# A decoder block's convolution from two shifted copies of its input, with paired 64-column matmuls, and result rows moved by GpSimd's queue

### Which function is being tuned?

```python
proj = x @ w_in + b_in
q, k, v, g_attn, u_lru, g_lru, gate_logits = split(proj)
# branch A: rotary q, k; dilated attention, three groups; times silu(g_attn)
y_a = (attn * silu(g_attn)) @ w_attn_proj
# branch B
u = conv_b + sum(pad(u_lru)[:, j:j + S] * conv_w[j] for j in range(4))
r, i = sigmoid(block_diag(u, w_r) + b_r), sigmoid(block_diag(u, w_i) + b_i)
log_a = -8 * r * softplus(-lam)
h = scan(a=exp(log_a), b=sqrt(1 - exp(2 * log_a)) * i * u)
y_b = (h * silu(g_lru)) @ w_lru_proj
out = (sigmoid(gA) * y_a + sigmoid(gB) * y_b) @ w_out + b_out
x = layer_norm(alpha * x + out)
```

### What does the change do?

The diagonal matrices come from DRAM once (`TW`). A transfer by SyncE's queue copies each u tile, for each half of its channels, twice into `U2`: 64 partitions as they are, 64 shifted by one column. A matmul over those 128 partitions then makes two taps at once for 64 channels; four matmuls, each 64 columns wide on the weight side, make the tile. In the end stage's first eleven iterations VectorE evacuates the convolution in ScalarE's place. The tiles of branch B in the main stage lie 3.6 slots apart each, in place of pairs that are two slots apart, and the convolution comes four slots after u, not two. Space is found by five weight buffers for six (nine for ten in the end stage) and one buffer for the bias of v. Output rows are loaded and stored by GpSimd's queue, with six homes for four, and the last three blocks' rows are loaded, and x and bias added, in iterations 36 to 41.

```diff
-    _a = UNIT_AT[2] + 2 + 72 * (_t // 2) // 10 + 2 * (_t % 2)
-    R_U[_a], R_C[_a + 2], R_G[_a + 4], R_X[_a + 5] = _t, _t, _t, _t
+    _a = UNIT_AT[2] + 2 + 36 * _t // 10
+    R_U[_a], R_4[_a + 1], R_C[_a + 4], R_G[_a + 6], R_X[_a + 7] = _t, _t, _t, _t, _t
...
-NWA, NWB = 6, 10
+NWA, NWB = 5, 9
...
+            def taps(t):
+                sp.wait_ge(s_u, t + 1)
+                sp.wait_ge(s_ub, t + 1)
+                if t:
+                    sp.wait_ge(s_cv, t)
+                for g in range(2):
+                    u = Us[t % 2][64 * g:64 * g + 64, UO - 3:UO - 3 + 514]
+                    shifted = bass.AP(u.tensor, u.offset, [list(u.ap[0]), [1, 2], [1, 514]])
+                    sp.dma_start(out=U2[:, 516 * g:516 * g + 514], in_=shifted).then_inc(d_u4, 16)
...
             def conv(t):
                 dst = take("cv:%d" % t)
-                pe.wait_ge(s_u, t + 1)
-                pe.wait_ge(s_ub, t + 1)
-                pe.wait_ge(s_dg, 4 * (t // 4 if t < 32 else t - 24) + 4)
-                for tap in range(4):
-                    ins = pe.matmul(dst[:, 0:512], lhsT=DG[:, 128 * tap:128 * tap + 128], rhs=Us[t % 2][:, UO - 3 + tap:UO - 3 + tap + 512],
-                                    start=(tap == 0), stop=(tap == 3))
+                if t == 0:
+                    pe.wait_ge(d_tw, 16)
+                pe.wait_ge(d_u4, 32 * t + 32)
+                at = 256 * channel(t)
+                for q in range(2):
+                    for g in range(2):
+                        w = TW[:, at + 128 * q + 64 * g:at + 128 * q + 64 * g + 64]
+                        ins = pe.matmul(dst[64 * g:64 * g + 64, 0:512], lhsT=w, rhs=U2[:, 516 * g + 2 * q:516 * g + 2 * q + 512],
+                                        start=(q == 0), stop=(q == 1), skip_group_check=True)
                 ins.then_inc(s_cv, 1)
...
-                if 1 <= i < 33:
+                if LM < i < 33:
                     read_conv(t - 1)
...
-            def taps(g):
-                ch = g % 8
-                if g:
-                    dve.wait_ge(s_cv, 4 * g if g < 8 else 32 + g - 8)
-                for tap in range(4):
-                    dve.tensor_scalar(out=DG[:, 128 * tap:128 * tap + 128], in0=ident, scalar1=col(C_CW + ch * 4 + tap), scalar2=None,
-                                      op0=ALU.mult).then_inc(s_dg, 1)
+            def read_conv(t):
+                dve.wait_ge(s_cv, t + 1)
+                dve.wait_ge(s_gi, t - 1)
+                dve.wait_ge(s_ic, t - 1)
+                dve.tensor_scalar(out=Ct[t % 2], in0=bank("cv:%d" % t)[:, 0:512], scalar1=col(C_CB + channel(t)), scalar2=None,
+                                  op0=ALU.add).then_inc(s_c, 1)
...
+                if i == 36:
+                    pool.wait_ge(s_h, 64)
+                    pool.wait_ge(s_hg, 32)
+                    for b in (13, 14, 15):
+                        load_row(b)
...
+                if 39 <= i < 42:
+                    b = i - 26
+                    pool.wait_ge(d_row[home(b)], 16)
+                    pool.tensor_tensor(out=row[home(b)], in0=row[home(b)], in1=bcb[0], op=ALU.add).then_inc(s_xl, 1)
...
                     pool.tensor_tensor(out=row[home(b)], in0=row[home(b)], in1=bcb[2], op=ALU.add).then_inc(s_yo, 1)
+                    pool.wait_ge(s_yo, b + 1)
+                    store(b)
```

More of the change, by code:

```diff
@@ L16 @@
 GROUP = {1: 0, 4: 1, 16: 2}
-C_BIN, C_CW, C_CB, C_BR, C_BI, C_LAM, C_FLAG, C_ONE, C_MHALF, NCST = 0, 72, 104, 112, 120, 128, 136, 137, 138, 140
-D_HBIN, D_HBR, D_HBI, D_HSC, D_SC1, D_FBU, D_TMP, D_FBK, NCST2 = 0, 36, 44, 52, 60, 68, 76, 92, 104
-B_ID, B_ONES, B_HONES, NCB = 0, 128, 192, 256
+C_BIN, C_CB, C_BR, C_BI, C_LAM, C_FLAG, C_ONE, C_MHALF, NCST = 0, 72, 80, 88, 96, 104, 105, 106, 108
+D_HBIN, D_HBR, D_HBI, D_HSC, D_SC1, D_FBU, D_FBK, NCST2 = 0, 36, 44, 52, 60, 68, 76, 88
+B_ONES, B_HONES, NCB = 0, 64, 128
 def dil(u):
@@ L87 @@
     _key = (_slot[0], _slot[1])
-    if _key not in WLAST and _key != ("v", 1):
+    if _key not in WLAST and _key not in (("v", 1), ("q", 1)):
         WORDER.append(_key)
@@ L112 @@
     SIN_AT.setdefault(ROPE_AT[TABS[_e - NTAB][2]] + 3, []).append(_e)
-R_U, R_C, R_G, R_X, R_Q, R_S = {}, {}, {}, {}, {}, {}
+R_U, R_4, R_C, R_G, R_X, R_Q, R_S = {}, {}, {}, {}, {}, {}, {}
 for _t in range(32):
-    _a = UNIT_AT[2] + 2 + 72 * (_t // 2) // 10 + 2 * (_t % 2)
-    R_U[_a], R_C[_a + 2], R_G[_a + 4], R_X[_a + 5] = _t, _t, _t, _t
+    _a = UNIT_AT[2] + 2 + 36 * _t // 10
+    R_U[_a], R_4[_a + 1], R_C[_a + 4], R_G[_a + 6], R_X[_a + 7] = _t, _t, _t, _t, _t
     if _t % 2:
-        _q = next((n for n in (_a + 6, _a + 7) if n + 1 not in POINT), _a + 6)
-        R_Q[_q], R_S[_a + 8] = _t, _t
+        _q = next((n for n in (_a + 8, _a + 7) if n + 1 not in POINT), _a + 8)
+        R_Q[_q], R_S[_a + 9] = _t, _t
 assert max(R_U) < UNIT_AT[9]
@@ L133 @@
         else:
-            FIN_G[_at], FIN_R[_at + 2], FIN_W[_at + 2], FIN_B[_at + 3], FIN_M[_at + 5] = _f, _f, _f, _f, _f
+            FIN_G[_at], FIN_R[_at + 2], FIN_W[_at + 2], FIN_B[_at + 3], FIN_M[_at + 6] = _f, _f, _f, _f, _f
 for _d in (FIN_G, FIN_R, FIN_W, FIN_B, FIN_M):
@@ L219, in build @@
     bd_d = dt("bd", [128, 1024])
+    tw_d = dt("tw", [128, 2048])
     wap_d = dt("wap", [4, 128, 1024])
@@ L249, in build @@
         KQV = f32("KQV", 10240)
-        PPs = f32("PP", 3 * 512 + 512 + 256)
+        PPs = f32("PP", 3 * 512 + 512 + 128)
         knks = f32("knks", 1536)
@@ L256, in build @@
         BD = sb("BD", [128, 1024], BF16)[:]
-        DG = sb("DG", [128, 512], BF16)[:]
+        TW = sb("TW", [128, 2048], BF16)[:]
+        U2 = sb("U2", [128, 1032], BF16)[:]
         bf = lambda ap: ap.bitcast(BF16)
@@ L265, in build @@
         sg = PPs[:, 1536:2048]
-        vb = [PPs[:, 2048 + 128 * i:2048 + 128 * i + 128] for i in range(2)]
+        vb = PPs[:, 2048:2176]
         NKN, NT1, NT2 = 3, 3, 2
@@ L273, in build @@
         wa = [bf(wA[:, 512 * i:512 * i + 512]) for i in range(NWA)]
-        wb = [wa[i] for i in (3, 4, 5, 0, 1, 2)] + [bf(tabs[:, 512 * i:512 * i + 512]) for i in range(4)]
+        wb = [wa[i] for i in (3, 4, 0, 1, 2)] + [bf(tabs[:, 512 * i:512 * i + 512]) for i in range(4)]
         wu = [AGv[:, 3, 1024 * i:1024 * i + 1024] for i in range(2)]
@@ L292, in build @@
         bcb = [tabs[:, 2048:3072], ACC[:, 0:1024], ACC[:, 1024:2048]]
-        row = [ACC[:, 2048:3072], ACC[:, 3072:4096], QT[1].bitcast(F32), RR[:, 0:1024]]
-        home = lambda b: 3 if b == 15 else b % 3
+        row = [ACC[:, 2048:3072], ACC[:, 3072:4096], QT[1].bitcast(F32)] + [RR[:, 1024 * i:1024 * i + 1024] for i in range(3)]
+        home = lambda b: b % 3 if b < 13 else b - 10
         stats = [small[:, 24 * i:24 * i + 12] for i in range(2)]
@@ L358, in build @@
         d_v1 = sem("d_v1")
+        d_q1 = sem("d_q1")
+        d_u4 = sem("d_u4")
+        d_tw = sem("d_tw")
         d_wa = [sem("d_wa%d" % i) for i in range(NWA)]
@@ L363, in build @@
         d_sin = [sem("d_sin%d" % i) for i in range(NTAB)]
-        d_vb = [sem("d_vb%d" % i) for i in range(2)]
+        d_vb = sem("d_vb")
         d_ks = [sem("d_ks%d" % i) for i in range(NKN)]
@@ L372, in build @@
         d_bc = [sem("d_bc%d" % i) for i in range(3)]
-        d_row = [sem("d_row%d" % i) for i in range(4)]
-        d_y = [sem("d_y%d" % i) for i in range(4)]
+        d_row = [sem("d_row%d" % i) for i in range(6)]
+        d_y = [sem("d_y%d" % i) for i in range(6)]
         s_const = sem("s_const")
@@ L429, in build @@
         s_xb = sem("s_xb")
+        s_xl = sem("s_xl")
         s_ys = sem("s_ys")
@@ L484, in load_vb @@
                 at_b = 128 * (4 * GROUP[dil(u)] + u // 3)
-                if u >= 2:
-                    sp.wait_ge(s_vk, VS[u - 2])
-                sp.dma_start(out=vb[u % 2], in_=vb_d[:, at_b:at_b + 128]).then_inc(d_vb[u % 2], 16)
+                if u >= 1:
+                    sp.wait_ge(s_vk, VS[u - 1])
+                sp.dma_start(out=vb, in_=vb_d[:, at_b:at_b + 128]).then_inc(d_vb, 16)
             def load_cos(e):
@@ L534, in sp_program @@
                     swap(ROPE_OF[n], SLOTS[n][4])
+                if n in R_4:
+                    taps(R_4[n])
                 if n == 5:
@@ L541, in sp_program @@
                     load_sin(e)
-                for u in range(2, 12):
-                    if n == UNIT_AT[u] - 1:
+                for u in range(1, 12):
+                    if n == UNIT_AT[u]:
                         load_vb(u)
@@ L550, in sp_program @@
                     spread(FIN_B[n])
[L552 to L560, removed]
+            for i in range(32):
+                n = NS + i
+                taps(32 + i)
                 if n in FIN_W:
@@ L566, in sp_program @@
                     gather(FIN_G[n])
[L567 to L587, removed]
+                if i == 17:
+                    sp.wait_ge(s_fin, 16)
+                    sp.wait_ge(s_t1, N_ROPE)
+                    sp.wait_ge(s_t2, N_ROPE)
+                    sp.wait_ge(s_S, 96)
```

(80 more changed lines are left out.)

14 lines of the change are left out of this document (3 added, 11 removed).

### What did one profiled run look like?

How to read it: one execution, slowest core, us unless ns; L and a number is a source line. 1 busy time by engine, 2 the same in 40 slices (tenths; PEclk the granted TensorE clock), 3 DMA queues, 4 the chain that set the end, 5 groups by cost and what they waited for, 6 DMA issues and landing times.

```text
span 1165.2 us, 24826 instructions; the slowest of 8 cores (1153.5 to 1165.2 us)
## 1 busy us (share of the span) xinstructions
PE 1038.2 (89%) x7432; PEld 525.4 (45%) x7432; DVE 725.9 (62%) x1223; ACT 680.3 (58%) x892; POOL 534.3 (46%) x621
## 2 busy tenths in 40 slices
PE   4889999898897979999989977669999999999982
PEld 1456454445454444645556442224444444444430
DVE  1454477677556858667956555646566667786454
ACT  1216567687756758777434466846776666762221
POOL 5336445355333434444746643403343544556654
PEclk9899999899989999999999997979999999999997
DMA  9997352444323353324354346875974666464622
GB/s 152 205 204 162 79 112 79 90 125 109 76 62 81 85 110 118 96 75 101 109 137 145 96 71 99 126 129 102 223 125 77 115 130 118 106 127 121 140 80 106
DMA packets 88880, 134.13 MB, mean 115 GB/s; under 512 B 15024, under 2 KB 40880, under 8 KB 88752
## 3 DMA queue, kind: packets, MB, share of 16 engines
q0 software_dynamic: 36880, 60.11, 33.2%
q1 hardware_dynamic: 51872, 72.45, 20.4%
HBM read 168.76 MB, written 8.45 MB: 152 GB/s over the span
## 4 chain that ended last, share of the span: by engine, by line
PE 66%; DMA 12%; DVE 9%; issue 5%; ACT 4%; POOL 2%; DVEq 1%; SPq 0%; ACTq 0%; POOLq 0%
PE p L612 21%; PE p L750 13%; PE p L740 8%; PE p L817 5%; DMA s_ACC<-rd 5%; PE pSS L778 4%; PE p L696 3%; DMA s_knks<-s_knks 3%; DVE s_RR L1092 3%; PE p L808 3%; DMA s_XT<-xT 2%; PE p L660 2%; DVE s_RR L1086 2%; PE pSS L626 2%; DMA rd<-s_rc 2%
## 5 line engine op out<-in xcount | busy, mean ns | idle before, releaser
L750 PE MATMUL p<-s_XT,s_wA 128*128 128x512 bf16 (+1 forms) x1088 | 257.9, 386 | 30.6 <-DMA s_XT<-xT 20.8
L1283 POOL TENSOR_TENSOR s_t<-s_knks,s_tabs 128x512 f32<-128x512 bf16 x120 | 151.5, 1269 | 106.4 <-DMA s_knks<-s_knks 95.2
L1291 POOL TENSOR_SCALAR_AFFINE_SELECT s_PP<-s_PP 128x512 bf16<-128x512 bf16 x96 | 71.6, 745 | 276.5 <-ACT s_PP L845 276.4
L750 PEld LDWEIGHTS p<-s_XT,s_wA 128*128 128x128 bf16 x1088 | 100.3, 100 | 168.1 <-issue 70.3
L1001 DVE SCALAR_TENSOR_TENSOR s_t<-p,s_cst,s_tabs 128x512 f32<-128x512 f32 x120 | 86.7, 734 | 118.6 <-ACT s_knks L929 112.5
L929 ACT ACTIVATE s_knks<-p,s_cst 128x512 bf16<-128x512 f32 x120 | 80.2, 672 | 131.5 <-PE p L750 109.7
L612 PE MATMUL p<-s_XT,s_wA 128*128 128x512 bf16 x624 | 146.6, 389 | 7.8 <-DVE s_knks L1104 7.8
L740 PE MATMUL p<-s_wA,s_XT 128*128 128x128 bf16 x1952 | 132.0, 228 | 7.3 <-DVE s_t L1001 6.1
L740 PEld LDWEIGHTS p<-s_wA,s_XT 128*128 128x128 bf16 x1952 | 123.4, 125 | 26.3 <-issue 24.1
L1012 DVE TENSOR_TENSOR s_KQV<-s_t 128x512 bf16<-128x512 f32 x120 | 101.7, 847 | 43.8 <-POOL s_t L1283 42.9
L845 ACT ACTIVATE s_PP<-pSS 128x1024 bf16<-128x1024 f32 x96 | 99.5, 1037 | 35.1 <-PE pSS L640 34.3
(11 more groups left out here) (124 smaller groups left out, 1758.3 us busy)
## 6 DMA issues: line engine op xcount, KB each, us to landing
s_tabs<-tab SPq DMA_DIRECT2D x126, 256.0 KB, 3.8
s_wA<-win POOLq DMA_DIRECT2D x117, 256.0 KB, 6.0
s_knks<-s_knks SPq DMA_DIRECT2D x232, 64.0 KB, 2.3
s_tabs<-win POOLq DMA_DIRECT2D x50, 256.0 KB, 5.6
s_XT<-xT POOLq DMA_DIRECT2D x7, 1024.0 KB, 54.5
s_ACC<-xres SPq DMA_DIRECT2D x10, 512.0 KB, 6.8
y<-s_ACC SPq DMA_DIRECT2D x10, 512.0 KB, 2.7
s_ACC<-rd SPq DMA_DIRECT2D x16, 256.0 KB
```

The source lines that it names most:

```text
L750: ins = pe.matmul(dst[:, 0:cols], lhsT=w[:, 128 * kc:128 * kc + 128], rhs=xcols(kc, lo, cols), start=(kc == 0), stop=(kc == 7))
L1283: pool.tensor_tensor(out=t2[i % NT2][:, 0:cols], in0=ks[i % NKN][:, 0:cols], in1=tab[e % NTAB][:, 512:512 + cols], op=ALU.mult).then_inc(s ...
L1291: pool.affine_select(out=p[:, :, 0, :], in_=p[:, :, 0, :], pattern=[[0, 4], [-1, 128]], base=0, channel_multiplier=1, compare_op=ALU.is_ge ...
```

### What were the times without the change?

| what | value |
|---|---|
| median of 3 runs | 1171.29 us (1167.57 to 1205.64) |
| the profiled execution | 1166.74 us, its slowest core's span 1165.2 us |
| TensorE busy over the span | 1038.2 us (89%) |
| VectorE, ScalarE, GpSimd busy | 725.9, 680.3, 534.3 us |
| 400 to 600 us: TensorE busy, granted clock | 184.63 of 200 us, 0.99 |
| 720 to 780 us | 41.47 of 60 us, 0.81 |
| 780 to 860 us | 80.00 of 80 us, 0.97 |
| 1140 to 1165 us | 4.58 of 25 us, 0.76 |

### What was predicted before the run?

TensorE was taken to set the pace from 780 to 1120 us, with a layer norm chain in the last 42 us. Gains of 6.8 + 8 + 3 + 6 + 6 = 30 us gave 1141 us, range 1126 to 1157.

### Did it help?

The edit cost 4.8% of the run time.

The changed kernel takes 1256.57 us in the median of its 4 runs (1226.89 to 1296.72), the kernel before 1172.20 us in 4. In two of the changed kernel's runs one die had a lower granted clock than the other; without them, and without the one such run of the kernel before, the ratio is 1.0485, with a 95% interval of 1.0424 to 1.0546, so the kernel is slower by about 57 us. The profiled execution took 1226.89 us; its slowest core, core 0, has a span of 1225.4 us.

A forecast was written before the change was run, and what follows sets the result against it.

The forecast's parts named there:

- waits would shrink by 6 us net: TensorE's convolution waits: 11.8 us for scaled identities go, waits for the shifted copy and VectorE's evacuation come; 6 us net gain.
- the identities' 11.8 us of waiting: Convolutions' waits for the scaled identities, 11.8 us, were to go because the weights are now loaded once.
- TensorE's own work would shrink: Each convolution's four matmuls were to take 0.55 us, not 0.86 us; over 64 convolutions, gains of 6.8, 8 and 3 us.
- 6.8 us of them for the merge: 22 of the 64 convolutions lie in TensorE's full stretch; at 0.31 us less each they were to give 6.8 us.
- 3 us for the change of stages: Ten convolutions at the change of stages were to give 3 us through shorter matmuls.
- the end would be 6 us shorter: End chain: three GpSimd row additions of 2.33 us made ahead, less the issue of stores; about 6 us gained.
- 0.5 to 0.6 us a store: GpSimd's price for issuing each output store, 0.5 to 0.6 us, judged by its weight loads.
- the main stage would be 8 us shorter: 32 convolutions in the main stage save 9.9 us of TensorE's work, of which 8 us counted, since part turns into waiting.
- The way to a slower kernel: In short stages the copy series ends after TensorE's slot, rotary swaps queue behind; 1.2 us on each of 64 tiles, 1218 us.

### Why was the prediction wrong?

A faster kernel was forecast, 1141 us, and it came out slower by 4.85%. The main cause: TensorE waits for the shifted copy of u, which stands between ScalarE's read of u and the convolution, and the convolution stands ahead of the next u in TensorE's order. It makes up about half of the loss: the median core's span grew by 62.0 us, from 1157.2 to 1219.2 us, and with every copy made but none awaited it was 1190.2 us, 29.0 us less. Issuing the late rows from SyncE's queue gave 23.2 us back, and a place of its own for the second unit's v bias 9.0 us. By the slowest core, as the kernel is timed, the copies not awaited brought less: 1206.36 us, 3.55% above the kernel before.

- **That waits would shrink by 6 us net.** This step failed. It put the transfer at the 2.3 us that the rotary swaps take and let it hide. A copy takes 2.3 us at best, 4.0 us in the median, and 2.4 to 10.4 us from 700 to 860 us, where GpSimd's weight loads take 59.2% of the DMA engines' time; that these loads are what holds the copies up was not tried. The Trainium skill ("DMA: Bandwidth & Descriptors", "Issuing engines are not separate DMA queues") says that transfers started by different engines run on the same 16 DMA engines and interleave; the copies' spread of 2.4 to 10.4 us, at a DMA share of 0.71, agrees. TensorE waited 57.2 us in all for copies, where it had waited 15.9 us for the scaled identities. With the copies made but not awaited, the stretch from the main stage's end to the last branch projection fell from 468.2 to 434.4 us, and with none made to 433.4 us. The copies' own traffic was not the trouble: made or left out, the stretch differs by 1.0 us. With the late rows on SyncE's queue, the second bias buffer and the old spacing of branch B put back and the copies awaited, the kernel took 1201.51 us, 3.3% more than before the change; with the wait alone taken away, 1166.09 us, no different from before.
- **That the identities' 11.8 us of waiting would be gained.** They went, but other waits took their place: at the change of stages TensorE stood idle for 30.5 us before (median of eight cores), and for 29.6 us in the kernel with those three parts put back and no copy awaited, now for VectorE, ScalarE and weights.
- **That TensorE's own work would shrink.** The size was right: four narrow matmuls take 0.55 us to the next one's start, as forecast, where the wide four took 0.86 us. The Trainium skill ("TensorEngine Tiling (Array Packing)", "When to Use Tiling") offers twofold column tiling where a matmul's weight side has 64 columns or fewer; 0.55 us against 0.86 us agrees in kind, a factor of 1.6. What it would bring was right in the sum only, by luck. With the wait gone, the stretch behind the main stage is 9 to 11 us shorter than before the change (432.6 to 434.4 against 443.2 us), and 9.8 us were forecast for it, but 6.8 us of them for the merge, which gained 1.2 us (335.6 to 334.4 us), and 3 us for the change of stages, which gained 9.4 us (107.6 to 98.2 us).
- **What no term held: the clock.** Behind a wait of 8.97 us TensorE worked at the lower of its two levels, 1.2 GHz: at a granted clock of 0.50 eight matmuls took 3.59 us, and 1.90 us at 1.00. The Trainium skill ("TensorE: Matmul & The Clock Gate", "Part 1") has the array fall from 2.4 to 1.2 GHz when it idles, and these rows agree. In the kernel with three parts put back TensorE was busy at the change of stages for 78.5 us with the copies awaited and for 69.0 us without (medians of eight cores), for the same matmuls; so an estimate of what the clock added there is some 9 us.
- **That the end would be 6 us shorter.** The mechanism was right, the price of GpSimd's queue was not. With the stores of blocks 5 to 15 and the loads of blocks 8 to 15 issued by SyncE, the end took 38.1 us, 6.1 us less than the 44.2 us before the change. In the changed kernel it took 60.2 us. GpSimd works in order, so its stores, its wait for one to land before the next load (1.64 us at 1159.6 us, and up to 5.8 us earlier), and the advanced row additions of 2.36 us delay the last merge addition, and TensorE waits 8.9 us for it, where it waited 0.7 us before. And the program ends 12.2 us after the last store's issue, not 2.9 us. Forecast for all that were 0.5 to 0.6 us a store. What the order of GpSimd's work and the late finish cost each was not tried.
- **That the main stage would be 8 us shorter.** It was 10.7 us longer. It lasts 598.0 us with no copies at all, so with the even spacing (3.6 slots) the waits for them aren't the reason. With the old schedule it takes 597.8 us with the waits and 589.8 us without: even spacing and the wait that it avoids cost about the same. Even then it stays 4.4 us above the 585.4 us of before, though its matmuls are shorter: TensorE's waits for VectorE grew from 29.2 to 40.1 us there, in the mean of eight cores. Its waits for weights are 0.9 us at most on a core, so the missing weight buffer doesn't show as a wait of its own; why VectorE is later, no run tells.
- **What wasn't seen: the single bias buffer.** The second unit's v bias can be loaded only once the first unit has used it. The load was issued at 83.91 us, while the DMA engines moved 198 GB/s, landed 9.6 us later, and VectorE waited 9.1 us for it. With a place of its own the first scores came at 88.1 us, not 96.0 us.
- **The way to a slower kernel** that the prediction named, the longer series ending after TensorE's slot, is the one that happened, given a chance of 0.05. That its price of 1218 us comes close to the 1226.89 us of the profiled execution is luck: it spread 1.2 us over each of 64 tiles, while the trace has 57.2 us in 18 waits, 12 of them (48.9 us) from 700 to 860 us, and half of the loss lies elsewhere.

Open are why VectorE is later in the main stage, and why single cores are granted a clock of about 0.80 from 90 to 170 us in several kernels, which with the copies unawaited uses up on the slowest core what the median core gains.

### What carries over to other kernels?

A transfer put between two engines' steps is priced at its landing time in the stretch where it runs, with the loads that share the DMA engines there, not at that of another small transfer averaged over the kernel. If its consumer stands ahead of independent work in the same engine's order, the excess is a wait, and here the lower clock behind it made it dearer. Time taken off an engine that waits for others in part of the kernel comes back only where it sets the pace. Before an in-order engine is given stores, ask what it must still deliver behind them; and one buffer for two costs nothing only where its reload doesn't fall among full queues.

### What did the runs show of the hardware that wasn't expected?

- A copy from SBUF to SBUF of 64 x 2 rows of 514 bf16 took from 2.3 to 10.4 us to land. These are the landing times (us, min, median, max) of the changed kernel's copies, first from 140 to 690 us, then from 700 to 860 us:

```profile
DMA to landing us min/median/max: 2.3/2.7/8.4
...
DMA to landing us min/median/max: 2.4/4.3/10.4
```

- Where GpSimd issued the last store, the span ended 12.2 us after that issue on core 0, and 12.2 to 12.3 us after it on the other seven. Where SyncE issued it, 2.9 us before the change and 3.5 us with the late rows moved back. The last store itself lands 2.9 to 3.0 us after its issue from GpSimd, so some 9.3 us lie behind its landing; what fills them, the trace doesn't show.
- Pairs of matmuls with 64 columns and all 128 rows ran at 0.55 us for four of 512, the same as pairs of 64 columns and 64 rows.
